# Gate products at other pauses of recurrence and attention, a small output stored later, first token rows between the second unit's weights

**Profile.** The page is one execution under the profiler, slowest core; times in us unless marked ns, Lnnn a source line. Parts: engine busy times, 40 slices in busy tenths (PEclk is TensorE's granted clock), DMA queues, the critical chain, the costliest instruction groups (busy, mean ns, idle before and its releaser), DMA issues. The chain is left out here.

```text
span 2488.8 us, 32609 instructions
## 1 busy us (share of the span) xinstructions
PE 2266.8 (91%) x12964; PEld 1395.2 (56%) x12964; DVE 871.5 (35%) x1721; ACT 551.5 (22%) x1092; POOL 568.0 (23%) x588
## 2 busy tenths in 40 slices
PE   2999999998999999799959999999989999959992
PEld 1555667775677655233335556777757766533330
DVE  1100555445344335111150008444634444341114
ACT  1100131112344421111130003111134443111112
POOL 0000201225000430555210002032420007036541
PEclk8999989999999999799979999899999999979996
DMA  9342211102110853998764312110121138259855
GB/s 326 141 165 86 56 55 36 53 29 80 56 50 22 307 179 149 384 339 325 244 244 145 128 43 83 53 36 32 52 79 56 35 124 281 102 216 376 319 197 177
DMA packets 181495, 364.59 MB, mean 146 GB/s; under 512 B 54273, under 2 KB 121441, under 8 KB 167649
## 3 DMA queue, kind: packets, MB, share of 16 engines
q1 hardware_dynamic: 135600, 203.04, 23.7%
q0 software_dynamic: 39168, 136.39, 14.4%
q10 hardware_dynamic: 6576, 23.08, 2.6%
HBM read 427.85 MB, written 54.10 MB: 194 GB/s over the span
## 5 line engine op out<-in xcount | busy, mean ns | idle before, releaser
L567 PE MATMUL psum<-arena,h 128*128 128x320 f32 x2048 | 621.2, 447 | 12.5 <-ACT h L585 9.6
L567 PEld LDWEIGHTS psum<-arena,h 128*128 128x128 f32 x2048 | 376.4, 194 | 152.2 <-issue 20.2
L407 PE MATMUL psum<-arena 128*128 128x413 f32 (+3 forms) x1184 | 386.9, 487 | 0.0
L407 PEld LDWEIGHTS psum<-arena 128*128 128x128 f32 x1184 | 209.1, 191 | 169.8 <-issue 169.8
L1879 PE MATMUL psum<-arena 128*64 128x512 f32 x1152 | 262.4, 609 | 7.2 <-ACT arena L1956 3.5
L1617 POOL DMA_INDIRECT arena<-in_moe_w,wrow x144 | 143.6, 997 | 231.9 <-issue 136.6
L1879 PEld LDWEIGHTS psum<-arena 128*64 128x64 f32 x1152 | 82.4, 140 | 162.3 <-issue 157.5
L1774 PE MATMUL psum<-arena 128*128 128x320 f32 x512 | 138.3, 433 | 2.3 <-ACT arena L1924 2.3
L1785 PE MATMUL psum<-arena 128*128 128x512 f32 x320 | 140.5, 594 | 0.0
L458 DVE COPY arena<-psum 128x413 f32<-128x413 f32 (+2 forms) x36 | 17.6, 490 | 334.6 <-PE psum L407 334.6
L1902 PE MATMUL psum<-arena 128*64 128x512 f32 x576 | 131.4, 598 | 0.9 <-ACT arena L1974 0.9
(11 more groups left out here) (313 smaller groups left out, 2775.1 us busy)
## 6 DMA issues: line engine op xcount, KB each, us to landing
arena<-in_ada_w SPq DMA_DIRECT2D x24, 2048.0 KB, 11.8
h<-in_w_in SPq DMA_DIRECT2D x32, 1024.0 KB, 5.3
gate_rows<-h SPq DMA_DIRECT2D x128, 160.0 KB, 1.8
arena<-gate_rows SPq DMA_DIRECT2D x16, 1280.0 KB, 10.6
y_rows<-arena ACTq DMA_DIRECT2D x72, 256.0 KB, 6.4
arena<-in_w_in SPq DMA_DIRECT2D x8, 1652.0 KB, 7.1
arena<-mod_rows SPq DMA_DIRECT2D x24, 512.0 KB, 6.9
arena<-in_w_branch SPq DMA_DIRECT2D x16, 512.0 KB, 9.0
```

The lines of the kernel that those rows point to most:

```text
L407: ins = nc.tensor.matmul(psum[:, 4 + i % 4, 0:w], lhs, rhs, start=(k == 0), stop=(k == KD - 1))
L567: ins = nc.tensor.matmul(psum[:, gate_bank(i), 0:HT], gw[c % 2][:, k, f:f + P], gate_xt[:, k, half:half + HT], start=(k == 0), stop=(k == ...
```

**Timings so far.**

| what | us |
|---|---|
| median of 3 runs | 2495.75 (2493.88 to 2497.1) |
| the profiled execution, its own time | 2490.87 |
| its span in the profile | 2488.8 |
| TensorE matmul busy | 2266.8 (91%) |
| VectorE busy | 871.5 (35%) |
| ScalarE busy | 551.5 (22%) |
| gate products (L567) busy, 2048 instructions | 621.2 |
| mean granted TensorE clock | 0.953 |

**Computes.**

```python
xm = rmsnorm(h, lp['norm1']) * (1.0 + sc1) + sh1
proj = xm @ lp['w_in']
(qkv_a, gate_a, a_a, b_a, q_b, k_b, v_b, u_c, v_c, q_d, k_d, v_d, mgate) = jnp.split(proj, split_points(), axis=-1)
o_a, s_gdn = gdn_mixer(...)          # chunked recurrence
o_b = diff_attention(...)            # 4 heads, two softmaxes each
o_c = sgu_mixer(...)
o_d = attend(qd_use, kd_all, vd_all, ...)   # 4 heads
up = jnp.einsum('btnw,nwd->btnd', br, lp['w_branch'])
gt = jax.nn.sigmoid(mgate.reshape(B, T, N_BRANCH, D_MODEL))
merged = jnp.sum(gt * up, axis=2)
h = h + g1 * (merged @ lp['w_out'])
...
h = h + g2 * hier_moe(xm2, ...)      # 16 experts, top 2 of one group
```

**Patch.**

- The counts of gate products before and between the steps of recurrence and attention change: 6 more before the first squares' sums, 2 before each of three waits between the key products, 7 after the first scores; an attention item has 3 in the first tile and 4 in the others, where it had 4, and 4 or 5. What is left of the 512 is issued behind the last item, as before.
- ScalarE's copies follow these counts, and one more stands between two square roots at the start of attention.
- SyncE stores nine gate blocks, not two, before it waits for the normalised keys and stores the output `gk`.
- GpSimd issues the second half of unit 1's up weights after the first tile's token rows, not before the wait for the slots.

```diff
--- before.py
+++ after.py
@@ -635,7 +635,7 @@
 
 
 
-            FILL_PRE = 22 * KD + 1
+            FILL_PRE = 22 * KD + 13
             FILL_K, FILL_KK, FILL_X, FILL_T, FILL_U, FILL_S, FILL_Y = 2, 3, 3, 1, 1, 2, 2
             FILL_STEP = FILL_K + FILL_KK + FILL_X + len(LEVELS) * (FILL_T + FILL_U) + FILL_S + FILL_Y
             GDN_FILL = FILL_PRE + NT * FILL_STEP + 4
@@ -705,7 +705,7 @@
                 @block.tensor
                 def _(pe):
                     fill = gate_filler(pe, l, 0)
-                    fill(10 * KD)
+                    fill(10 * KD + 6)
 
                     for c in range(4):
                         pe.wait_ge(G["sq"], c + 1)
@@ -754,6 +754,7 @@
                     decay_rows(0)
                     for t in range(NT):
                         if t >= 2:
+                            fill(2)
                             pe.wait_ge(G["kk16"], t - 1)
                         half_ = 2 * (t % 2)
                         for hh in range(H):
@@ -915,14 +916,14 @@
                         own.tell(nc.scalar.activation(sig[:, c % 2, :], bank(2 * (c % 2), 2)[:, 0:CONV_OUT], ACT.Sqrt,
                                                       bias=eps64_col if c < 2 else eps_col,
                                                       scale=float(DK) if c < 2 else 1.0), G["sqrt"])
-                        evac(10 + c)
+                        evac(11 + c if c else 10)
                     act.wait_ge(G["ab_abs"], 1)
                     own.link(nc.scalar.activation(abe, abx, ACT.Exp))
                     own.tell(nc.scalar.activation(abe, abe, ACT.Ln, bias=one_col), G["ab_exp"])
                     for t in range(NT):
                         act.wait_ge(G["tr_ps"], t + 1)
                         own.tell(nc.scalar.activation(kvtok[:, t, :], psum[:, 4 + t % 2, :], ACT.Copy), G["tr_done"])
-                        evac(14 + t // 2)
+                        evac(15 + t // 2)
                     act.wait_ge(G["gcols"], 1)
                     own.link(nc.scalar.activation(eg, gcols[:, :, 0:8], ACT.Exp))
                     own.link(nc.scalar.activation(ekd[:, :, 0:8], gbk[:, :, 8:16], ACT.Exp))
@@ -937,9 +938,9 @@
                     act.wait_ge(G["e16_in"], 1)
                     own.send(nc.scalar.activation(D16.rearrange("p i d b -> p (i d b)"), D16.rearrange("p i d b -> p (i d b)"),
                                                   ACT.Exp), G["e16_out"])
-                    evac(19)
+                    evac(21)
                     act.wait_ge(G["lb_ps"], LBB + 1)
-                    evac(21)
+                    evac(23)
                     for step in range(NT):
                         done = FILL_PRE + FILL_STEP * step + FILL_K + FILL_KK
                         for d in range(2):
@@ -1186,8 +1187,8 @@
             dss = sm(720, NT * H)
             SC_B = 32 ** -0.5
             osq, oss, gng = ar(QPRE, NT, 256), ar(QPRE + 1280, NT * H), ar(QPRE + 1300, DK)
-            ATT_HEAD = (3 * KD, 3 * KD, 3)
-            ATT_PRE = GDN_FILL + ATT_HEAD[0] + ATT_HEAD[1] + 5 * ATT_HEAD[2]
+            ATT_HEAD = (3 * KD, 3 * KD, 3, 7)
+            ATT_PRE = GDN_FILL + ATT_HEAD[0] + ATT_HEAD[1] + 5 * ATT_HEAD[2] + ATT_HEAD[3]
             HEADS = (0, 1, 2, 3, 4, 6, 5, 7)
             units = [(t, j, u) for t in range(NT) for j in HEADS for u in range(2 if j < H else 1)]
             att_items = [(t, j) for t in range(NT) for j in HEADS]
@@ -1195,7 +1196,7 @@
             DIFF_DONE = att_items.index((NT - 1, H - 1)) + 1
             units_of = [[n for n, x in enumerate(units) if x[:2] == item] for item in att_items]
             scored_with = [[n, n + 1] if n % 2 == 0 else [] for n in (us[0] for us in units_of)]
-            item_fill = [0 if i >= NI else 4 if att_items[i][0] == 0 or att_items[i][1] in (H, H + 1) else 5 for i in range(NI + 1)]
+            item_fill = [0 if i >= NI else 3 if att_items[i][0] == 0 else 4 for i in range(NI + 1)]
             o_ps = psum[:, 5, P:P + DK]
             with nc.Block() as block:
                 @block.sync
@@ -1216,11 +1217,11 @@
                     for dst, src in ((outs["dk"], ptok[:, 0, C_KB:C_KB + 256]), (outs["dv"], ptok[:, 0, C_VB:C_VB + 256]),
                                      (outs["gv"], ptok[:, 0, C_VD:C_VD + 128])):
                         sp.dma_start(dst[0, ds(l, 1)].rearrange("a s h d -> (a s) (h d)"), src).then_inc(B["ctx_out"], 16)
-                    move_gates(sp, l, range(GDN_ITEMS, GDN_ITEMS + 2))
+                    move_gates(sp, l, range(GDN_ITEMS, GDN_ITEMS + 9))
                     sp.wait_ge(B["qd_ready"], NT)
                     sp.dma_start(outs["gk"][0, ds(l, 1)].rearrange("a s h d -> (a s) (h d)"), qdn[:, 0, 256:384])\
                       .then_inc(B["ctx_out"], 16)
-                    move_gates(sp, l, range(GDN_ITEMS + 2, GITEMS))
+                    move_gates(sp, l, range(GDN_ITEMS + 9, GITEMS))
 
                 @block.tensor
                 def _(pe):
@@ -1317,6 +1318,7 @@
 
 
                     scores(0)
+                    fill(ATT_HEAD[3])
                     for i in range(NI + 1):
                         if i + 1 < NI:
                             scores(i + 1)
@@ -1337,9 +1339,10 @@
                     evac(GDN_FILL // KD)
                     act.wait_ge(B["oreduced"], 1)
                     own.tell(nc.scalar.activation(oss, oss, ACT.Sqrt, bias=eps_col, scale=1.0 / DK), B["ostd"])
+                    evac(GDN_FILL // KD + 1)
                     act.wait_ge(B["rstd_in"], 1)
                     own.send(nc.scalar.activation(qss, qss, ACT.Sqrt, bias=eps_col, scale=1.0 / DK), B["qstd"])
-                    evac(GDN_FILL // KD + 1)
+                    evac(GDN_FILL // KD + 2)
                     act.wait_ge(B["vss"], 1)
                     own.tell(nc.scalar.activation(vss, vss, ACT.Sqrt, bias=eps_col, scale=1.0 / 256), B["rstd"])
                     evac((GDN_FILL + ATT_HEAD[0]) // KD)
@@ -1359,7 +1362,7 @@
                             own.settle(B["own_a"])
                         own.tell(nc.scalar.activation(qk[:, 4:7, cols], psum[:, 1, 0:384]
                                                       .rearrange("p (a b) -> p a b", a=3), ACT.Copy), B["tr_done"])
-                        evac((ATT_PRE - (5 - i) * ATT_HEAD[2]) // KD)
+                        evac((ATT_PRE - ATT_HEAD[3] - (5 - i) * ATT_HEAD[2]) // KD)
                     act.wait_ge(B["lam_e"], 1)
                     own.tell(nc.scalar.activation(lsum, lsum, ACT.Exp), B["lam"])
                     evac(ATT_PRE // KD)
@@ -1612,8 +1615,9 @@
             rows_of = lambda name: a[name].rearrange("l e (p k) n -> (l e p) (k n)", p=P)
             w1r, w3r, w2r = rows_of("moe_w1"), rows_of("moe_w3"), rows_of("moe_w2")
 
-            def load_up(u):
-                for i, rows in enumerate((w1r, w3r)):
+            def load_up(u, parts=(0, 1)):
+                for i in parts:
+                    rows = (w1r, w3r)[i]
                     nc.gpsimd.indirect_dma_start(
                         out=wup[u % NS][:, i * 2048:(i + 1) * 2048], out_offset=None, in_=rows,
                         in_offset=bass.IndirectOffsetOnAxis(ap=wrow[:, unit_of(u), :], axis=0),
@@ -2213,11 +2217,12 @@
                         own.link(ins) if w > 1 else own.tell(ins, M["scaled"])
                 g.wait_ge(M["wrow"], 1)
                 load_up(0)
-                load_up(1)
+                load_up(1, (0,))
                 g.wait_ge(M["slots"], 1)
                 g.wait_ge(M["mod_ps"], 2)
                 g.wait_ge(M["stored"], 16 * NT)
                 gather(0)
+                load_up(1, (1,))
                 gather(1)
 
             def experts_gpsimd(g):
```

**Effect.** Change in run time: -1.3%.

| | before | after |
|---|---|---|
| median, us | 2494.82 (4 runs, 2493.4 to 2497.1) | 2461.49 (4 runs, 2459.76 to 2464.15) |
| ratio to the kernel before, 95% interval | 1 | 0.9867 (0.9849 to 0.9884) |
| profiled execution: its time, its span, us | 2490.87, 2488.8 | 2464.15, 2462.1 |
| TensorE matmul busy, us | 2266.8 | 2251.9 |
| span less matmul busy, us | 222.0 | 210.2 |

The change saves 33.3 us by the medians (1.3%). The two profiled executions are only 26.7 us apart: that of the kernel before was faster than its four runs, that of the kernel after the slowest of its four. The work of TensorE is the same in both kernels, so the 14.9 us less of matmul busy time between the two profiles is clock, and the other 11.8 us are idle time.

The account below looks back on a forecast made before the run. TensorE, busy 91% of the span, was taken as the bound. Terms 25 (pauses) + 4 (last items) + 8 (clock) + 3 (token rows) - 3 (late products) = 37, called 39 us faster: 2457 us, range 2445 to 2471.

Parts of the forecast that it names:

- shorter dips: Beside the other pauses: shorter clock dips also go, the reason for saying 39 us faster where the terms sum to 37.
- 25 us of pauses filled: Recurrence and attention: waits filled at first squares (6.4 us), key products (5.7), second scores (6.6), ScalarE's gate copies (6.3); 25 us.
- The wait behind the key output: Gate products wait 9.6 us for ScalarE, mostly a gate store queued behind the key output; 6.3 us of it saved.
- the first squares: Before the first squares' sums: 6 more products cover a wait of 6.4 us, both layers together.
- The items can give up a product each: Attention items: softmax chain is not the limit; ScalarE idled 1.71 us, so a product of 0.59 us less is covered.
- 4 us in the last items, which had run out of products: Last attention items: they ran out of products and now have them, about 4 us gained.
- 8 us of clock: Behind the 3.3 us pause and the wait for squares: slow clock gone (eight instructions took 4.63 us, not 2.37), 8 us.
- 3 us for the first token rows: Experts stage: token rows one half weight earlier, 2.5 us a layer; first layer limited by weights, so 3 us in all.
- 3 us lost for the seven products behind the last item: End of attention: their gate rows must be copied and stored before merge loads start, costing about 1.5 us a layer.

**Why the prediction was right.**

The forecast was 2457 us (2445 to 2471), faster; measured were 2461.49 against 2494.82 us, 33.3 us saved where 39 had been forecast. The main cause is the one that was forecast: TensorE bounds the recurrence and the attention, and gate products moved out of attention items into pauses shorten the items by their full length, fill the pauses and take away the slow clock behind them. Both item stretches together went from 387.5 to 368.2 us, with the other engines' work all but unchanged.

The split was another than forecast. Pauses and waits, gains less losses, were to bring 29 us and the clock 8, or 10 with what the forecast allowed for shorter dips. Between the two profiles, which are 26.7 us apart, 11.8 us are idle time and 14.9 are clock. That the total came out 4.5 us from the forecast is in part luck.

Point by point:

- *25 us of pauses filled.* Some 17 of it held. The waits between the key products (5.7 us) are gone, and those before the second scores fell from 6.6 to 1.8 us. With the products taken out again the kernel took 2473.6 us (12 more) in the first case and 2469.1 us (7.6 more) in the second. The wait behind the key output, 6.3 us, was real and is gone: with the gate stores held back again the kernel took 2470.6 us, 9.1 more. A wait for VectorE in the same stretch (L1242, before it L1241) grew from 2.3 to 4.0 us. For the first squares the step failed: 3.2 us of wait a layer became 2.9 us of waits for ScalarE's copies of gate blocks, because six more products push each block's start ahead of the place where ScalarE copies. Without these six the kernel took 2465.0 us, only 3.5 more, and in that stretch the difference is clock (3.8 us, against 0.7 of idle time).
- *The items can give up a product each.* Right: TensorE's idle time in the items rose only from 3.9 to 4.6 us a layer, so the softmax chain was not the limit.
- *4 us in the last items, which had run out of products.* Failed. They held 3.1 us of idle time a layer, shown below, and with products in them two waits of 1.72 and 0.79 us were left: 0.6 us a layer were gained. The waits for ScalarE's copy of the transposed probabilities stayed.
- *8 us of clock.* Right where it was looked for, and too small as a whole. It had been counted behind the pauses of over 3 us. With the moved products counted at 0.54 us each, 3.6 us came back behind the squares and 5.0 behind the first scores. Left out were the three pauses of 0.72, 1.06 and 1.07 us between the key products, but for 2 us allowed for all shorter dips: 7.4 us came back there. In the stretch up to the recurrence's steps the granted clock was 0.88 in both layers, and it is 1.00 and 0.92 after the change.
- *3 us for the first token rows.* Failed: they land 2.5 us a layer earlier, and the experts stage then waits up to 3.7 us longer for weights. With the old order of the loads the kernel took 2461.5 us, with the new one 2461.49 (the times alone leave room for some 4 us). From the slot map to the third tile's up products it is 42.2 and 42.9 us in the two traces with the old order, first layer, and 42.2 to 44.7 in the six with the new one. The DMA engines were busy without a break there (409 GB/s and a share of 1.0 in the mean over 55 us of the kernel before), so a changed order only changes who waits.
- *3 us lost for the seven products behind the last item.* The mechanism was right: the late store holds the merge's first loads back, and TensorE waits for the branch weights (4.7 us in both layers) at the start of the branch products. With these products inside items the kernel took 2454.2 us, 7.3 less by the medians and 3.5 by the ratios to the kernel before; the stretches of items and merge are 3.8 us shorter. So the loss was 3 us or more.

So the clock's term was too small, and three on the other side were too favourable or failed (squares, last items, token rows).

The last items of the kernel before, first layer:

```profile
812.26 1.54 PE L1314 MATMUL psum<-arena 128*128 128x64 f32 x10 [1.79 <-ACT arena L1387]
814.34 1.30 PE L1298 MATMUL psum<-consts,arena 128*128 128x128 f32 x5 [0.54 <-DVE arena L1475]
816.43 2.39 PE L1314 MATMUL psum<-arena 128*128 128x64 f32 x10 [0.79 <-ACT arena L1387]
```

The granted clock in the stretch before the recurrence's steps, kernel before (its first layer; the second has 41.86 us and 0.88 too) and kernel after, first and second layer (the last columns are granted clock, DMA share and GB/s):

```profile
368.90:411.02 42.12, 41.86 (x182) 33.01 (x180) 26.73 (x73) 2.92 (x6) 0.00 (x0) 0.88 0.14 45
```

```profile
370.27:407.43 37.16, 36.90 (x182) 28.99 (x180) 26.27 (x72) 3.25 (x7) 0.00 (x0) 1.00 0.17 56
1570.68:1611.20 40.52, 40.25 (x183) 31.21 (x181) 26.01 (x72) 3.25 (x7) 0.00 (x0) 0.92 0.16 51
```

The same instructions, without a pause at the key products in either layer, ran 3.4 us longer in the second. The Trainium skill, page "TensorE: Matmul & The Clock Gate", section "What's actually happening", says that the monitor behind the clock gate is free-running and does not start anew with the kernel. By that the same code may meet a slow stretch in one place and not in another, and this trace agrees (36.90 and 40.25 us).

The Trainium skill, page "DMA: Bandwidth & Descriptors", section "Two DMAs through the same engine are not ordered", says that within one queue of one DMA engine descriptors start in order. By that, token rows asked for one weight half earlier come earlier and that half comes later; the trace agrees, with 2.5 us less of the one wait and, in the first layer, 3.7 us more idle time behind it.

**What to carry to other kernels.**

Where an engine is the bound and has filler work, price a pause by its length and by the busy time of what follows it, compared at both clocks, even where it is only a microsecond. After moving filler, look at its whole way: whether the engine that drains it is in time at the new places (six products at the squares brought about 4 us, where pause and clock together had promised about 10), and whether the last of it now ends behind everything else (3 to 7 us lost here). In a stretch whose DMA engines never rest, bringing one load forward is no gain until the loads behind it are counted.

**What the runs showed of the hardware that was not expected.**

- Pauses of about a microsecond went with a slow clock every time. In all four layers, two each of two kernels, with three pauses of 0.7 to 1.1 us between small key products, the 32 small products and 32 gate instructions behind them took 17.6 to 18.5 us together (6.54 and 11.08 in the case shown). In the twelve layers of the six kernels without the pauses they took 12.6 to 16.0 us, in six of them 12.6. So a slow stretch came behind the pauses in every case seen and was longer there, but shorter ones also came without pauses.
- Slow stretches move between executions without a change in the code before them. In the first layer the programs of the kernel after and of the kernel with the gate stores held back again are the same up to attention. With the stretch from the small products to the recurrence's steps TensorE was busy 36.90 us in the one and 38.58 in the other, at a granted clock of 1.00 and 0.96. Single profiles of these kernels differ by several microseconds of busy time for that reason, so the clock's share of 14.9 us is that of one pair of profiles.
